# Moving the query projection of the second recurrence into the delta stage of a two-layer mixer kernel

## What was changed

The query group leaves the projection stage (four groups of columns are left there) and is made in the delta stage, in eight pieces of 128 columns by half of the contraction. A piece is loaded into one buffer, rounded by ACT, its remainder made by POOL, and multiplied in four steps of three matmuls that stand between the levels. The sums are gathered in the bank that held lane 1's values and states (`PS[:, 7]`), and ACT copies them out after each second piece. Both lanes now use `PS[:, 3]` for corner, values and states, and so wait for each other there. `HQ` takes the room of the values of the delta stage's input; the temporaries of the projection stage go to `HI`; its SiLU is made from `HQ`.

```diff
             def _(sp):
+                def load_query(p):
+                    u, half = divmod(p, 2)
+                    sp.dma_start(FRAW[:, :, :], w_query[:, 4 * half:4 * half + 4, u * P:(u + 1) * P]).then_inc(query_in, 16)
+                load_query(0)
                 early.load(sp)
+                for p in range(1, PIECES):
+                    sp.wait_ge(query_lo, p)
+                    load_query(p)
...
             def _(pool):
+                def query_low(p):
+                    pool.wait_ge(query_hi, p + 1)
+                    pool.tensor_tensor(FLO[:, :, :], FRAW[:, :, :], FHI[:, :, :], ALU.subtract).then_inc(query_lo, 1)
...
                 for m in range(CH + 1):
                     j = m - 1
+                    if m < CH:
+                        query_low(2 * m + 1)
                     for d in lanes:
                         if m < CH:
                             level_mask(m, d, 3)
...
+                    if m < CH - 1:
+                        query_low(2 * m + 2)
                     for d in lanes:
                         if m and j < CH - 1:
                             keys_decayed(j, d)
...
                 def new_values(m, d):
-                    pe.wait_ge(S["ttf"][d], m + 1)
+                    for e in lanes:
+                        pe.wait_ge(S["ttf"][e], m + 1)
...
+                    if d:
+                        if m < CH - 1:
+                            pe.wait_ge(S["vnc"][0], m + 1)
+                        else:
+                            pe.wait_ge(query_kept, 4)
...
                 def state(m, d):
                     pe.wait_ge(S["kd"][d], m + 1)
+                    if d:
+                        pe.wait_ge(S["su"][0], m + 1)
+                    else:
+                        pe.wait_ge(S["vnc"][1], m + 1)
...
+                def query_step(p, i):
+                    u, half = divmod(p, 2)
+                    k = 4 * half + i
...
+                    last = product(pe, query_bank, [(FHI[:, i, :], FLO[:, i, :], pair[0][:, k, :], pair[1][:, k, :])], first=k == 0, final=k == 7)
...
+                for i in range(4):
+                    query_step(0, i)
                 for m in range(CH + 1):
...
                     products(level_d, 2)
+                    query_steps_of(2 * m + 1, 0, 1)
...
                     products(level_p, 3)
+                    query_steps_of(2 * m + 1, 2, 3)
...
                     products(level_d, 3)
+                    if m:
+                        new_values(j, 0)
...
                     products(level_p, 4)
                     if m:
-                        new_values(j, 0)
+                        new_values(j, 1)
                     products(level_d, 4)
-                    if m:
-                        new_values(j, 1)
+                    if m and levels:
+                        state(j, 0)
                     products(level_p, 5)
+                    query_steps_of(2 * m + 2, 0, 1)
                     if m:
                         outputs(j, 0)
                     products(level_d, 5)
+                    query_steps_of(2 * m + 2, 2, 3)
                     if m:
                         if levels:
-                            state(j, 0)
+                            state(j, 1)
                         outputs(j, 1)
-                        if levels:
-                            state(j, 1)
...
             def _(act):
+                def query_high(p):
+                    act.wait_ge(query_in, 16 * (p + 1))
+                    if p:
+                        act.wait_ge(query_steps, p)
+                    act.copy(FHI[:, :, :], FRAW[:, :, :]).then_inc(query_hi, 1)
+                def keep_query(u):
+                    act.wait_ge(query_steps, 2 * u + 2)
+                    act.copy(HQ[:, u, :], query_bank).then_inc(query_kept, 1)
...
                     keep(1)
+                    if levels:
+                        query_high(2 * m + 1)
...
                     keep(3)
+                    if m:
+                        new_values_times_beta(j, 0)
                     if after:
                         decays(m + 1, 1)
                     keep(4)
+                    if m:
+                        new_values_times_beta(j, 1)
+                    if levels:
+                        keep_query(m)
+                    if after:
+                        query_high(2 * m + 2)
                     if after:
                         for d in lanes:
                             times_beta(m + 1, d)
-                    if m:
-                        new_values_times_beta(j, 0)
-                        new_values_times_beta(j, 1)
                     keep(5)
...
-HGRN_COL, HGRN_ORDER = 4 * 512 + 16, (1, 2, 3, 0, 4)
+HGRN_ORDER = (1, 2, 3, 4)
...
-    E0, E1 = HQ[:, 0:2, :], HQ[:, 2:4, :]
+    E0, E1 = HI[:, 0:2, :], HI[:, 2:4, :]
...
                 act.wait_ge(proj.sem, proj.place["unit2_1"])
+                act.wait_ge(dve_st.sem, dve_st.place["lf1_3"])
                 for c in range(4):
                     act_st.done(act.copy(HI[:, c, :], bank(2, c)), f"hi{c}")
-                act.wait_ge(dve_st.sem, dve_st.place["lf1_3"])
-                for g, dst in ((3, HQ), (4, HG)):
...
+                for m in range(4):
+                    act_st.done(act.activation(HQ[:, m, :], HQ[:, m, :], ACT.Silu), f"query{m}")
+                for m in range(4):
+                    act.wait_ge(proj.sem, proj.place[f"unit3_{m}"])
+                    act_st.done(act.activation(HG[:, m, :], bank(3, m), ACT.Silu), f"silu3_{m}")
```

More of the change, by code:

```diff
@@ L699, in per_head, with delta_stage @@
     return bank.rearrange("p (h n) -> p h n", h=4)
-def delta_stage(nc, signals, PS, C, QKV, KTOK, VTOK, BETA, G, O, spare, parked, new, early):
+HGRN_COL = 4 * 512 + 16
+def delta_stage(nc, signals, PS, C, QKV, KTOK, VTOK, BETA, G, O, spare, parked, new, early, pair, HQ, w_query):
     lanes = (0, 1)
@@ L727, in delta_stage @@
              "ttd", "off", "raws", "p6", "tcd", "d6", "ttf", "qk", "qkc", "qkm", "kg", "ks", "r", "vn", "vnc", "qg", "o", "oc", "oa", "kd", "st", "sd", "su")
-    with signals.stage(*[f"delta_{n}{d}" for n in kinds for d in lanes]) as sems:
+    FRAW, FHI, FLO = new("FRAW", [P, 4, P]), new("FHI", [P, 4, P], F32R), new("FLO", [P, 4, P], F32R)
+    SCORES, PIECES = new("SCORES", [P, 4, 512]), 8
+    with signals.stage(*[f"delta_{n}{d}" for n in kinds for d in lanes], "query_in", "query_hi", "query_lo", "query_steps", "query_kept") as sems:
         S = {n: sems[2 * k:2 * k + 2] for k, n in enumerate(kinds)}
+        query_in, query_hi, query_lo, query_steps, query_kept = sems[-5:]
         chunk = lambda m, d: m if d == 0 else CH - 1 - m
@@ L732, in delta_stage @@
         hb = lambda d, n, h: bank(d, n)[:, h * P:(h + 1) * P]
+        query_bank, shared = PS[:, 7, :], PS[:, 3, :]
+        value_bank = lambda m, d: query_bank if d and m == CH - 1 else shared
+        head = lambda b, h: b[:, h * P:(h + 1) * P]
+        corner_at = shared[:, 0:4 * W].rearrange("p (h n) -> p h n", h=4)
         k_of = lambda h, c: QKV[:, 4 + h, c * P:(c + 1) * P]
@@ L744, in delta_stage @@
         row = lambda ap: ap.rearrange("p h n -> p (h n)")
-        SCORES = QKV[:, 8:12, :]
         shared_with = lambda m, d: (m, d) if m < 2 else (CH - 1 - m, 1 - d)
@@ L805, in _ @@
                 last.then_inc(S["mk"][1], 1)
+                query_low(0)
                 for n in range(3):
@@ L927, in last_d @@
                         else:
+                            pe.wait_ge(S["ngc"][d], 2)
                             pe.wait_ge(S["ld"][d], 2)
@@ L931, in last_d @@
                             one, two = FIRST[d], SECOND[d]
-                            last = pe.matmul(small(d, 3, 0)[one, h, :], PQ[two, h, :], B[d]["TTF"][two, h, two], start=True, stop=True)
+                            last = pe.matmul(corner_at[one, h, :], PQ[two, h, :], B[d]["TTF"][two, h, two], start=True, stop=True)
                             if h == 3:
@@ L946, in new_values @@
                     b, c = B[d], chunk(m, d)
-                    pe.wait_ge(S["ttf"][d], m + 1)
+                    for e in lanes:
+                        pe.wait_ge(S["ttf"][e], m + 1)
                     if m:
                         pe.wait_ge(S["r"][d], m)
+                    if d:
[3 more added lines that the diff above has]
+                            pe.wait_ge(query_kept, 4)
                     for h in H4:
                         rhs = b["R"][:, h, :] if m else tok(VTOK, c)[:, h, :]
-                        last = pe.matmul(hb(d, 3, h), b["TTF"][:, h, :], rhs, start=True, stop=True)
+                        last = pe.matmul(head(value_bank(m, d), h), b["TTF"][:, h, :], rhs, start=True, stop=True)
                     last.then_inc(S["vn"][d], 1)
@@ L970, in state @@
                     pe.wait_ge(S["kd"][d], m + 1)
+                    if d:
+                        pe.wait_ge(S["su"][0], m + 1)
+                    else:
+                        pe.wait_ge(S["vnc"][1], m + 1)
```

(66 more changed lines are left out.)

## The program it belongs to

```python
h = _rmsnorm(x, mix_norm[l])
p = h @ w_in                              # 512 x 1024 by 1024 x IN_COLS
(qkv, z, beta_r, a_r, hq, hf_fwd, hf_bwd, hi, hgate, gate_dn, gate_hg) = _split(p, IN_SIZES)
...
o_f = _gated_delta_rule(q, k, v, beta[0], g[0])      # the other direction with everything flipped
...
qh = _to_heads(jax.nn.silu(hq.astype(f32)), HG_HEADS) * (HG_EXPAND ** -0.5)
ih = _to_heads(hi.astype(f32), HG_HEADS)
...
o_hf = _hgrn2_scan(qh, outs[0][0], ih, outs[0][1])
```

## Where the time went without the edit

| | |
|---|---|
| median time | 2851.13 us |
| time of the profiled execution | 2841.33 us |
| its span | 2839.5 us |
| PE busy | 2726.6 us (96%) |
| DVE busy | 1513.2 us (53%) |
| ACT busy | 1199.3 us (42%) |
| POOL busy | 850.1 us (30%) |
| mean granted TensorE clock | 0.982 |

### Profiler output for the unedited kernel

One profiled execution on the slowest core, in us unless ns is written; L12 is line 12 of the kernel. 1 busy time (PEld: TensorE's weight loads), 2 busy tenths in 40 slices (PEclk: granted clock), 3 DMA queues, 4 the chain that ended last, 5 costly groups with the idle time before them and its releaser, 6 DMA issues. The chain is left out here.

```text
span 2839.5 us, 48429 instructions
## 1 busy us (share of the span) xinstructions
PE 2726.6 (96%) x20434; PEld 2226.6 (78%) x20434; DVE 1513.2 (53%) x2273; ACT 1199.3 (42%) x1941; POOL 850.1 (30%) x476
## 2 busy tenths in 40 slices
PE   8989988999999999899989999999999999999999
PEld 6777877888888877778778888888787778888887
DVE  7565577357526475655863565364886543521120
ACT  5564665233212245645742332222545543442331
POOL 2343020024444423520200344443002224344433
PEclk9989999999999999899999999999999999999999
DMA  5102103333323331021033333232522223333322
GB/s 177 58 4 88 60 3 98 100 115 96 104 82 104 89 98 53 4 89 60 3 113 96 111 97 110 83 108 71 123 76 75 65 65 98 97 97 97 97 82 82
DMA packets 414585, 236.30 MB, mean 83 GB/s; under 512 B 24244, under 2 KB 404770, under 8 KB 413730
## 3 DMA queue, kind: packets, MB, share of 16 engines
q1 hardware_dynamic: 413490, 233.18, 28.2%
q10 hardware_dynamic: 880, 0.02, 0.0%
HBM read 226.88 MB, written 6.29 MB: 82 GB/s over the span
## 5 line engine op out<-in xcount | busy, mean ns | idle before, releaser
L2425 POOL TENSOR_TENSOR WLO<-RAW,WHI 128x1024 fp32r<-128x1024 f32 (+1 forms) x199 | 522.1, 2629 | 964.5 <-ACT WHI L2261 964.5
L146 PE MATMUL PS<-HHI,WHI 128*128 128x512 f32 x2016 | 795.8, 395 | 5.4 <-DVE WLO L3157 2.2
L147 PE MATMUL PS<-HLO,WHI 128*128 128x512 f32 x2016 | 787.2, 390 | 0.0
L148 PE MATMUL PS<-HHI,WLO 128*128 128x512 f32 x2016 | 786.7, 390 | 0.0
L146 PEld LDWEIGHTS PS<-HHI,WHI 128*128 128x128 f32 x2016 | 379.9, 188 | 98.1 <-issue 7.4
L147 PEld LDWEIGHTS PS<-HLO,WHI 128*128 128x128 f32 x2016 | 380.2, 189 | 80.3 <-issue 2.6
L148 PEld LDWEIGHTS PS<-HHI,WLO 128*128 128x128 f32 x2016 | 380.1, 189 | 79.8
L2261 ACT CAST WHI<-RAW 128x1024 fp32r<-128x1024 f32 (+1 forms) x202 | 221.7, 1102 | 508.4 <-PE PS L148 492.8
L2414 DVE TENSOR_TENSOR X<-X,PS 128x512 f32<-128x512 f32 x48 | 33.0, 688 | 334.1 <-PE PS L148 334.1
L3219 POOL TENSOR_TENSOR WLO<-RAW,WHI 128x1280 fp32r<-128x1280 f32 x31 | 91.3, 2947 | 317.7 <-ACT WHI L3102 317.7
L2397 DVE SCALAR_TENSOR_TENSOR ACC<-GP,PARS,ACC 128x512 f32<-128x512 f32 x88 | 163.0, 1853 | 3.1
(11 more groups left out here) (502 smaller groups left out, 4757.2 us busy)
## 6 DMA issues: line engine op xcount, KB each, us to landing
RAW<-in_w_up SPq DMA_DIRECT2D x88, 512.0 KB, 3.7
RAW<-in_w_mlp SPq DMA_DIRECT2D x64, 512.0 KB, 4.0
RAW<-in_w_in SPq DMA_DIRECT2D x46, 512.0 KB, 3.8
RAW<-in_w_down SPq DMA_DIRECT2D x32, 704.0 KB, 4.4
RAW<-in_w_in SPq DMA_DIRECT2D x20, 1024.0 KB, 5.0
RAW<-in_w_gate SPq DMA_DIRECT2D x32, 512.0 KB, 4.0
RAWQ<-in_w_in SPq DMA_DIRECT2D x24, 512.0 KB, 3.7
RAW<-in_w_out SPq DMA_DIRECT2D x24, 512.0 KB, 5.2
```

What stands on the lines that cost most here:

```text
L146: e.matmul(out, wh, xh, start=first and n == 0, stop=False)
L147: e.matmul(out, wh, xl, start=False, stop=False)
L148: last = e.matmul(out, wl, xh, start=False, stop=final and n == len(quads) - 1)
L2425: pool.tensor_tensor(slot(WLO, u), source(u), slot(WHI, u), ALU.subtract).then_inc(lo_s, 1)
```

## A guess before measuring

The prediction took TensorE to bound the projection stage. From 2851.1 us it took 43.5 us saved there and added 31 us of delta-stage growth: 2838.6 us, stated as 2839 us, range 2820 to 2857 us.

## Timing with the edit

Run time went up by 0.56%.

| | before | after |
|---|---|---|
| median time | 2851.12 us | 2865.22 us |
| range, four runs each | 2849.81 to 2852.3 | 2860.53 to 2869.61 |
| span of the profiled execution | 2839.5 us | 2867.8 us |
| mean granted clock in it | 0.982 | 0.979 |

The change made the kernel slower: ratio 1.0056, 95% interval 1.0043 to 1.007. The two profiled executions lie 28.3 us apart, twice the difference of the medians. Of this, 17.6 us lie in the two stages that were changed. The other 10.7 us lie in the rest of the program: it took 2372.1 us in the trace of the kernel before and 2376.9 to 2384.6 us in the traces of all seven other kernels here, so the execution of before was a quick one. The traces are used here for where time went, the medians for how much.

The account below looks back on a forecast made before the run.

Parts of the forecast that it names:

- The projection stage gets 43.5 us shorter: Projection stage, TensorE-bound: without the query group's 96 matmuls it ends 21.8 us earlier a layer, 43.5 us in both.
- the wait of ACT's copies for the forget gates: Projection stage: with temporaries in HI, ACT's copies wait for the forget gates, nearly done then; this should cost nothing.
- The delta stage grows by 15.5 us a layer: Delta stage: 21.8 us of matmuls, less 9 absorbed, plus 3 lost, about 15.5 us a layer, 31 in both.
- 3 us for waits and clock together: Delta stage: slower matmuls at half clock and POOL's late keys cost 3 us a layer beyond what is absorbed.
- one wait for the decayed keys: Delta stage: POOL's keys follow the next piece's remainder; some 4 us in two of four steps, partly replacing idle time.
- the sentence on how the forecast could fail: Delta stage: nothing absorbed, one-bank hand-over and late keys add waits; 25 us a layer, about 2858 us; slower: 0.22.
- A layer absorbs 9 us of the pieces by filling half of the idle time: Delta stage: some 18 us of PE idle between levels, half of it filled by the pieces, 9 us a layer.
- Half clock is part of a cost of 3 us: Delta stage: for some 20 us the granted clock is 0.50 and matmuls take twice as long; within the 3 us.
- its own window: Delta stage: the 112.80 us span in which the forecast read PE busy for 94.15 us, some 18 us idle.

## Looking back

### Why the prediction was wrong

**Forecast: 2839 us, faster, range 2820 to 2857. Measured: 2865.2 us, slower by 0.56%.** The direction and the range were both missed. The main cause is that both lanes of the delta stage were made to share one PSUM bank, which costs 26 us by itself, and next to it one position in POOL's order, which costs 19 us.

**The projection stage gets 43.5 us shorter: right.** It got 45.2 us shorter in the traces, a quarter of a group taking 5.44 us as before. That the wait of ACT's copies for the forget gates would cost nothing held too.

**The delta stage grows by 15.5 us a layer: wrong, and this is the step that failed.** It grew by 33.4 and 29.4 us. The sum was 21.8 us of matmuls, less 9 us absorbed, plus 3 us for waits and clock together. The 3 us failed most. It priced one wait for the decayed keys at some 4 us in two of the four steps and then set most of it against idle time that was there. The bank that both lanes share was put at nothing in the sum; it appeared only in the sentence on how the forecast could fail, together with the late keys, at 25 us a layer. That sentence named the right mechanism, and gave it too small a price and a chance of about one in five.

The runs split the change into three parts; ratios are of a kernel's time to that of the kernel before, timed beside it. The shared bank costs 26 us (1.0088). The query's move itself, on that bank and with POOL's remainder of each piece made behind the decayed keys, gives back some 28 us (to 0.999). POOL's order as it is in the changed kernel takes some 19 us of that again (to 1.0056).

**Main cause, first part: the shared bank.** Given to the kernel before by itself, with the query projection left where it was, it cost 26 us (2873.6 against 2847.4 us, ratio 1.0088). The same order of work with a bank for each lane cost nothing (ratio 0.9995), so it is the hand-over. Lane 1's state product has to wait until DVE has taken lane 0's new state out of the bank, which DVE does at the end of a step, after it has begun the inverse of the next chunk; TensorE stood for 7.4 us in the first layer there and 7.5 in the second. With lane 1's outputs put ahead of that product the bank cost 13 us.

The Trainium skill, page "PSUM — Partial Sum Buffer", section "PSUM bank collisions raise a hardware error", asks that PSUM be guarded by semaphores by bank and quadrant, not by address. No run here shows a collision. The waits that cost time here would be needed by address too, as the state of each lane fills all 512 columns of the bank.

**Main cause, second part: one position on POOL.** The remainder of a piece stood ahead of the decayed keys, and the piece is rounded by ACT only after it has scaled both lanes' values. POOL stood idle for 13.7 us in one step with the keys undone; TensorE waited 3.9 us for them in two steps of each layer, and DVE 8.2 us in one step for the masks behind them. With the remainder moved behind the keys the time fell from a ratio of 1.0056 to 0.999, about 19 us. The prediction had seen this wait and its size (3.9 us was measured, 4 forecast), but counted only TensorE's direct wait. In the step looked at, the delay went on over POOL's masks to DVE, and from there over the shared bank back to TensorE.

These are the delta stages of all eight kernels, both layers together, in us of one trace each. The two levels of the clock are 1.2 and 2.4 GHz:

| kernel | stages | TensorE busy | TensorE idle | at 1.2 GHz |
|---|---|---|---|---|
| before | 237.0 | 196.8 | 40.2 | 61.4 |
| before, changed order, a bank for each lane | 241.3 | 199.2 | 42.1 | 68.5 |
| before, shared bank | 263.3 | 204.5 | 58.8 | 82.2 |
| the same, lane 1's state product behind its outputs | 251.3 | 201.0 | 50.3 | 71.6 |
| changed | 299.8 | 245.7 | 54.1 | 61.4 |
| changed, remainder behind the keys | 276.3 | 235.2 | 41.1 | 34.1 |
| the same, lane 1's state product behind its outputs | 265.9 | 227.5 | 38.4 | 17.0 |
| changed, 8 of 96 matmuls kept | 287.0 | 215.4 | 71.7 | 95.6 |

The mean clock of the whole kernel, which every run lists, bears the last four rows out: 0.979 to 0.983 for the changed kernel, 0.983 to 0.988 with the remainder behind the keys, 0.986 to 0.987 with lane 1's state product moved too, and 0.971 to 0.974 with 8 of 96 matmuls kept.

**A layer absorbs 9 us of the pieces by filling half of the idle time: wrong in size and in half of its mechanism.** What the pieces cost where POOL's wait is out of the way is seen between the two kernels with the shared bank and lane 1's state product behind its outputs, 251.3 us without the pieces and 265.9 with them. So 43.5 us of matmuls cost 14.6 us, and some 14 us a layer were absorbed. Idle time fell by 12 us in both layers, 6 a layer. The other 17 us are put down to the clock: TensorE's busy time grew by 26.5 us and not by 43.5, while its time at 1.2 GHz fell from 71.6 to 17.0 us. In the medians the move saved 22 us between these two (1.0041 against 0.9964). In the changed kernel, set beside the one with the shared bank alone, only 7 of the 43.5 us were absorbed.

The kernel with both positions mended (POOL's remainder behind the keys, lane 1's state product behind its outputs) took 2835.6 us (ratio 0.9964), 3 us from the time that was forecast, and its delta stages took 28.9 us more than in the kernel before, where the forecast had 31. That is luck: more was absorbed than forecast, and what is left of the bank's cost, which the sum lacked, made up for it.

**The matmuls themselves were not the cause.** With 88 of 96 left out in each layer, and all loads, rounding and waits kept, the kernel took 2861.0 us, the same as with them within the intervals (ratio 1.0047 against 1.0056). The delta stage was set by its waits, and what TensorE no longer did it waited, at a lower clock.

**Half clock is part of a cost of 3 us: too small.** The forecast read some 20 us at half clock from two rows, while the mean of 0.85 over the 112.80 us of its own window comes to some 34; in the trace it was 34.1 us in the first layer and 27.3 in the second. That window also ended 8 us before the stage did: the whole stage had 20.5 us idle and not 18. In the changed kernel it was the same again: what the pieces gave the clock, the waits took back. So time at half clock is not what tells the changed kernel from the one before, but the clock is half of what the waits cost. From the changed kernel to the one with both positions mended, with the same matmuls, the delta stages lost 33.9 us: 15.7 of idle time and 18.2 of busy time.

One thing stays open. In the first layer the three kernels with full pieces show 6.2 to 7.1 us of "issue" ahead of the second product of a level (1.6 us before), time for which the profile names no releaser; in the second layer of the changed kernel it was 2.0 us, as against 2.4 us before. It does not come from the pieces alone: without them, the kernel with the changed order and a bank for each lane shows 6.7 us of it in its second layer.

### What to carry to other kernels

Work put into the gaps of a pipelined stage brings its hand-overs along, and their places in each engine's order decide what it costs: ask of every new wait what stands behind it on that engine, and follow that to the engine on the path. Where a buffer is freed for the new work by letting two lanes share another, the sharing has a price of its own; time it alone before the rest is built on it. If leaving the new work out hardly changes the time, the waits are what to mend. And a time that agrees with the forecast does not show that its terms were right.

### What the runs showed of the hardware

Where the granted clock was 0.50, matmuls took twice as long: in the kernel before with the shared bank, a pair of 128x128 matmuls followed the one before after 0.43 us at a clock of 0.50 (217 to 220 us) and after 0.22 us at 1.00 (211 to 213 us).

The granted clock of the delta stages fell as TensorE stood idle more, enough to hide most of a saving. It was 0.96 and 0.97 with the pieces in and both waits mended, 0.94 and 0.94 with only POOL's wait mended, 0.89 and 0.91 in the changed kernel, and 0.82 and 0.84 in the same kernel with 88 of 96 moved matmuls left out. TensorE ran at 1.2 GHz for 17 us of both stages in the first of these and for some 96 us in the last. So the moved matmuls were cheap for two reasons: they filled gaps, and with the gaps filled the other matmuls ran at 2.4 GHz for more of the time. Between the two kernels with the shared bank and lane 1's state product behind its outputs, without pieces and with them, the second was worth more, 17 us as against 12. The Trainium skill, page "TensorE: Matmul & The Clock Gate", section "What's actually happening", says that "the default state is throttled, and activity releases the throttle"; by that rule the kernel with less to do has the lower clock, and these four traces agree.
